# Final tiles of a MoE encoder layer: two choices stacked in one tile, the residual added on TensorE, the mean on ScalarE

## The diff under test

Each y tile in SBUF now holds 64 tokens: their first choices in partitions 0 to 63 and their second choices in partitions 64 to 127. A matrix of 128 rows and 64 columns, with one weight diagonal above the other, weighs and sums both choices in one matmul. The two halves of a 128-token tile go to the two halves of the PSUM partitions (two column groups). For ten of the twelve tiles `ALPHA * x1` is a matmul with a scaled identity into the same bank; for three of these it is done before y arrives, in place of 24 of the 44 small matmuls that fill the wait. For these ten, ScalarE takes the mean in a pass of its own over PSUM, and VectorE's first pass is left out. For tiles 5 and 8 VectorE adds x1 as before. The second pass is on VectorE for all tiles. All output stores are issued by SyncE, and each y load is split in two. The routing weights are moved to their new layout by four small DMAs during the expert stage.

```diff
-PE_TILES = (NT - 4, NT - 3)
+HP = P // 2
+VE_TILES = (5, 8)
+PE_AHEAD = (0, 2, 3)
...
-        diag = r.take("diag", [P, 2, NT, P])
+        diag = r.take("diag", [P, 2, NT, HP])
+        diag_x = r.take("diag_x", [P, P])
+        ident_2 = r.take("ident_2", [P, HP])
...
+                if q == 8 + N_EARLY:
+                    sp.wait_ge(S["tab_ready"], 6)
+                    for c in range(2):
+                        for h in range(2):
+                            sp.dma_start(wts_2[c * HP:(c + 1) * HP, h, :], wts[h * HP:(h + 1) * HP, c, :]).then_inc(S["w_moved"], 16)
...
-                    sp.wait_ge(S["y_summed"], 2 * (t - F_SLOTS + 1))
-                sp.dma_start(y0[s][:], y_d[bass.ds(t * P, P), :]).then_inc(y_loaded[Y_GROUP[t]], 16)
-                sp.dma_start(y1[s][:], y_d[bass.ds(T + t * P, P), :]).then_inc(y_loaded[Y_GROUP[t]], 16)
-            for t in range(NT - 2, NT):
+                    sp.wait_ge(S["y_summed"], t - F_SLOTS + 1)
+                for h in range(2):
+                    for c in range(2):
+                        sp.dma_start(y_half[s][h][c * HP:(c + 1) * HP, :], y_d[bass.ds(c * T + t * P + h * HP, HP), :]).then_inc(y_loaded[Y_GROUP[t]], 16)
+            for t in range(NT):
...
             for t in range(NT):
-                act.wait_ge(S["f_taken"], t + 1)
-                nc.scalar.activation(f_mean[:, t:t + 1], f_sum[:, t:t + 1], ACT.Copy, scale=-1.0 / D).then_inc(S["f_stats"], 1)
+                if t in VE_TILES:
+                    act.wait_ge(S["f_taken"], VE_TILES.index(t) + 1)
+                    nc.scalar.activation(f_mean[:, t:t + 1], f_sum[:, t:t + 1], ACT.Copy, scale=-1.0 / D).then_inc(S["f_stats"], 1)
+                    total = fin[t][:]
+                    out = squares[:]
+                else:
+                    act.wait_ge(S["y_summed"], t + 1)
+                    total = ps2[t % F_BANKS][:]
+                    out = halves(squares)
+                    nc.scalar.activation(halves(sums), total, ACT.Copy, scale=-1.0 / D, accum_out=f_mean[:, t:t + 1]).then_inc(S["f_stats"], 1)
                 act.wait_ge(S["f_stats"], 2 * t + 1)
-                nc.scalar.activation(squares[:], fin[t][:], ACT.Square, bias=f_mean[:, t:t + 1], accum_out=f_sqsum[:, t:t + 1]).then_inc(S["f_stats"], 1)
-                if t >= 3 and t - 3 not in PE_TILES:
-                    act.wait_ge(S["f_ready"], t - 2)
-                    f_store(t - 3)
...
+                nc.scalar.activation(out, total, ACT.Square, bias=f_mean[:, t:t + 1], accum_out=f_sqsum[:, t:t + 1]).then_inc(S["f_stats"], 1)
...
             for t in range(NT):
-                f_residual(t)
+                if t in VE_TILES:
+                    f_residual(t)
                 if t >= 1:
                     f_gain(t - 1)
-                if t >= 2 and t - 2 not in PE_TILES:
+                if t >= 2:
                     f_scale(t - 2)
...
-            warm(5, 44)
-
+            def x1_part(t):
+                for b in range(2):
+                    mm(ps[2 * (t % F_BANKS) + b][:], diag_x[:], fin[t][:, 512 * b:512 * (b + 1)], start=True, stop=False)
+
+            warm(5, 20)
+            pe.wait_ge(S["w_act"], 7)
+            pe.wait_ge(x1_loaded, 16 * NT)
+            for t in PE_AHEAD:
+                x1_part(t)
             for t in range(NT):
                 slot, bank = t % F_SLOTS, 2 * (t % F_BANKS)
...
                 if t >= F_BANKS:
-                    pe.wait_ge(S["f_taken"], t - F_BANKS + 1)
+                    u = t - F_BANKS
+                    if u in VE_TILES:
+                        pe.wait_ge(S["f_taken"], VE_TILES.index(u) + 1)
+                    else:
+                        pe.wait_ge(S["f_gained"], u + 1)
...
+                if t not in VE_TILES and t not in PE_AHEAD:
+                    x1_part(t)
+                pe.wait_ge(y_loaded[Y_GROUP[t]], 64 * Y_GROUP.count(Y_GROUP[t]))
                 for b in range(2):
                     n = slice(512 * b, 512 * (b + 1))
-                    mm(ps[bank + b][:], diag[:, 0, t, :], y0[slot][:, n], start=True, stop=False)
-                    mm(ps[bank + b][:], diag[:, 1, t, :], y1[slot][:, n], start=False, stop=True).then_inc(S["y_summed"], 1)
...
+                    for h in range(2):
+                        last = mm(ps[bank + b][h * HP:(h + 1) * HP, :], diag[:, h, t, :], y_half[slot][h][:, n], start=t in VE_TILES, stop=True)
+                last.then_inc(S["y_summed"], 1)
```

More of the change, by code:

```diff
@@ L323, in encoder @@
         gain = r.take("gain", [P, DQ])
+        wts_2 = r.take("wts_2", [P, 2, NT])
         assert r.at <= V0
@@ L334, in encoder @@
         low = F_SLOTS // 2
-        y0 = [r.take(f"y0_{s}", [P, D]) for s in range(low)]
-        y1 = [r.take(f"y1_{s}", [P, D]) for s in range(low)]
+        y_half = [[r.take(f"y{s}_{h}", [P, D]) for h in range(2)] for s in range(low)]
+        sums = r.take("sums", [P, D])
         squares = r.take("squares", [P, D])
@@ L339, in encoder @@
         r = Region(W0 + 48 * KB)
[L340 to L343, removed]
+        y_half += [[r.take(f"y{s}_{h}", [P, D]) for h in range(2)] for s in range(low, F_SLOTS)]
         assert r.at <= W0 + 96 * KB
[L345 to L348, removed]
+        assert V0 + 4 * KB * N_EARLY <= TOP0
         r = Region(TV0)
@@ L406, in encoder @@
             " idx_ready xe_made gu_done dn_done silu_made act_made ae_made gain_made y_ready y_idx"
-            " last_loaded y_summed f_taken f_stats f_rstd_made f_gained f_ready f_diag f_summed f_copied f_stored"
+            " last_loaded y_summed f_taken f_stats f_rstd_made f_gained f_ready f_stored w_moved"
             " dve_steps pool_steps dve_carrier pool_carrier"
@@ L671, in _ @@
                 if t >= F_SLOTS:
-                    sp.wait_ge(S["y_summed"], 2 * (t - F_SLOTS + 1))
-                sp.dma_start(y0[s][:], y_d[bass.ds(t * P, P), :]).then_inc(y_loaded[Y_GROUP[t]], 16)
-                sp.dma_start(y1[s][:], y_d[bass.ds(T + t * P, P), :]).then_inc(y_loaded[Y_GROUP[t]], 16)
-            for t in range(NT - 2, NT):
+                    sp.wait_ge(S["y_summed"], t - F_SLOTS + 1)
[3 more added lines that the diff above has]
+            for t in range(NT):
                 q = 0 if t < SEQ_TILES[0][1] else 1
                 for b in range(2 if t == NT - 1 else 1):
-                    sp.wait_ge(S["f_ready"], t - len(PE_TILES) + 1 + b)
+                    sp.wait_ge(S["f_ready"], t + 1 + b)
                     c = slice(512 * b, 512 * (b + 1)) if t == NT - 1 else slice(0, D)
@@ L1043, in make_diag @@
                 for t in range(first, end):
-                    for c in range(2):
-                        last = nc.scalar.activation(diag[:, c, t, :], ident[:], ACT.Copy, scale=wts[:, c, t:t + 1])
+                    for h in range(2):
+                        last = nc.scalar.activation(diag[:, h, t, :], ident_2[:], ACT.Copy, scale=wts_2[:, h, t:t + 1])
                 last.then_inc(S["w_act"], 1)
-            act.wait_ge(S["tab_ready"], 6)
+            act.wait_ge(S["w_moved"], 64)
             act.wait_ge(S["x1_stored"], 16 * NT)
@@ L1050, in _ @@
             act.wait_ge(S["ae_made"], SLOTS * quads)
+            nc.scalar.activation(diag_x[:], ident[:], ACT.Copy, scale=ALPHA).then_inc(S["w_act"], 1)
+            act.wait_ge(S["list_dve"], 7)
             make_diag(0, N_DIAG)
-            act.wait_ge(S["last_loaded"], 32)
-            nc.scalar.activation(bias_h[:], ln2_b[0:1, :], ACT.Copy).then_inc(S["w_act"], 1)
             make_diag(N_DIAG, NT)
-            def f_store(t):
-                q = 0 if t < SEQ_TILES[0][1] else 1
-                nc.scalar.dma_start(y_out[q][bass.ds((t - SEQ_TILES[q][0]) * P, P), :], fin[t][:]).then_inc(S["f_stored"], 16)
@@ L1061, in f_copy @@
[L1061 to L1067, removed]
-            for t in range(NT):
-                act.wait_ge(S["f_taken"], t + 1)
-                nc.scalar.activation(f_mean[:, t:t + 1], f_sum[:, t:t + 1], ACT.Copy, scale=-1.0 / D).then_inc(S["f_stats"], 1)
-                act.wait_ge(S["f_stats"], 2 * t + 1)
-                nc.scalar.activation(squares[:], fin[t][:], ACT.Square, bias=f_mean[:, t:t + 1], accum_out=f_sqsum[:, t:t + 1]).then_inc(S["f_stats"], 1)
-                if t >= 3 and t - 3 not in PE_TILES:
-                    act.wait_ge(S["f_ready"], t - 2)
-                    f_store(t - 3)
-                if t - 1 in PE_TILES:
-                    act.wait_ge(S["f_rstd_made"], t)
-                    nc.scalar.activation(diag_r[:, PE_TILES.index(t - 1), :], ident[:], ACT.Copy, scale=f_rstd[:, t - 1:t]).then_inc(S["f_diag"], 1)
@@ L1080, in _ @@
-            for t in PE_TILES:
-                f_copy(t)
+            for t in range(NT):
+                if t in VE_TILES:
[8 more added lines that the diff above has]
+                    nc.scalar.activation(halves(sums), total, ACT.Copy, scale=-1.0 / D, accum_out=f_mean[:, t:t + 1]).then_inc(S["f_stats"], 1)
+                act.wait_ge(S["f_stats"], 2 * t + 1)
```

(25 more changed lines are left out.)

## The computation

```python
x = layer_norm(ALPHA * x + g1 * mix, ln1_g, ln1_b)
h = x * (1 + sc2) + sh2
y = hierarchical_moe(h.reshape(bsz * s, d), ...)   # sum over the two chosen experts of weight * y
return layer_norm(ALPHA * x + g2 * y, ln2_g, ln2_b)

def layer_norm(x, g, b):
    xf = x.astype(jnp.float32)
    mu = jnp.mean(xf, axis=-1, keepdims=True)
    xc = xf - mu
    var = jnp.mean(xc * xc, axis=-1, keepdims=True)
    return (xc * lax.rsqrt(var + LN_EPS) * g + b).astype(x.dtype)
```

## Where the time went without the edit

| | |
|---|---|
| time, median of 3 runs | 1137.96 us (1136.25 to 1138.77) |
| profiled execution | 1136.91 us, its span 1135.2 us |
| granted TensorE clock, mean | 0.994 |
| TensorE busy, whole span | 98% |
| VectorE, ScalarE, GpSimd busy | 50%, 16%, 32% |
| first y load issued | 1077.04 us |
| first matmul of the final stage | 1082.85 us |

### Profiler output for the unedited kernel

One profiled execution on the slowest core, in us unless ns is written; L12 is line 12 of the kernel. 1 busy time (PEld: TensorE's weight loads), 2 busy tenths in 40 slices (PEclk: granted clock), 3 DMA queues, 4 the chain that ended last, 5 costly groups with the idle time before them and its releaser, 6 DMA issues.

```text
span 1135.2 us, 37044 instructions
## 1 busy us (share of the span) xinstructions
PE 1110.8 (98%) x15204; PEld 799.9 (70%) x15205; DVE 572.5 (50%) x1475; ACT 177.6 (16%) x373; POOL 362.2 (32%) x574
## 2 busy tenths in 40 slices
PE   8999999999999999899999999999999999999998
PEld 7889999998878777656666666666666666666643
DVE  3555355457899999743333333333333333333368
ACT  3331111123122222120000000000000000000234
POOL 0043331001000000044444444444444444444323
PEclk9999999999999999899999999999999999999999
DMA  9964231015522356999999867999979999399996
GB/s 308 333 186 150 77 109 42 19 43 162 174 105 112 113 185 236 405 374 412 412 393 413 339 270 311 413 415 412 414 312 415 410 414 415 126 385 413 365 398 265
DMA packets 105347, 319.41 MB, mean 281 GB/s; under 512 B 14475, under 2 KB 46363, under 8 KB 88902
## 3 DMA queue, kind: packets, MB, share of 16 engines
q1 hardware_dynamic: 91366, 288.08, 66.1%
q0 software_dynamic: 12480, 25.23, 6.1%
q10 hardware_dynamic: 1440, 5.24, 1.1%
HBM read 289.63 MB, written 33.61 MB: 285 GB/s over the span
## 4 chain that ended last, share of the span: by engine, by line
PE 79%; DVE 12%; DMA 3%; issue 2%; SPq 2%; ACT 1%; DVEq 0%; POOL 0%; POOLq 0%
PE banks L1968 34%; PE banks L1978 17%; PE banks L1624 4%; PE banks L1625 4%; PE banks L1626 4%; PE banks L1611 2%; PE banks L1613 2%; PE banks L1612 2%; DVE h L1329 2%; PE banks L2034 2%; PE banks L2035 2%; DVE h L1332 1%; DMA ada_raw<-in_w_ada 1%; PE banks L1671 1%; DMA sh2b<-mod_rows 1%
## 5 line engine op out<-in xcount | busy, mean ns | idle before, releaser
L1968 PE MATMUL banks<-gu,xT 128*32 128x256 f32 x7168 | 407.8, 379 | 2.8 <-DVE act_s L1507 1.8
L1968 PEld LDWEIGHTS banks<-gu,xT 128*32 128x32 f32 x7168 | 241.2, 110 | 148.7 <-DVE xT L1503 2.2
L1978 PE MATMUL banks<-dn,aT 128*32 128x256 f32 x3584 | 214.4, 379 | 1.4 <-DVE aT L1511 1.4
L1978 PEld LDWEIGHTS banks<-dn,aT 128*32 128x32 f32 x3584 | 120.6, 110 | 74.3 <-DVE aT L1511 1.8
L1503 DVE STREAM_TRANSPOSE xT<-xg 128x256 f32<-128x256 f32 x113 | 50.4, 446 | 235.4 <-PE banks L1968 235.4
L765 POOL DMA_INDIRECT xg<-h_rows,g_idx x116 | 127.8, 1102 | 120.8 <-POOL g_idx L762 96.5
L777 POOL DMA_INDIRECT y_rows<-y_sb,s_idx x112 | 114.1, 1019 | 112.8 <-POOL s_idx L773 98.8
L1023 ACT ACTIVATE act_s<-banks 128x128 f32<-128x128 f32 x112 | 31.0, 277 | 546.5 <-PE banks L1968 546.5
L1624 PE MATMUL banks<-hT_h,win_h 128*128 128x256 f32 x384 | 110.0, 286 | 2.0 <-ACT z2T L889 1.1
L1625 PE MATMUL banks<-hT_l,win_h 128*128 128x256 f32 x384 | 107.2, 279 | 0.0
L1626 PE MATMUL banks<-hT_h,win_l 128*128 128x256 f32 x384 | 107.2, 279 | 0.0
(11 more groups left out here) (287 smaller groups left out, 1309.6 us busy)
## 6 DMA issues: line engine op xcount, KB each, us to landing
gu<-in_w_gate_up SPq DMA_DIRECT2D x128, 1024.0 KB, 15.3
dn<-in_w_down SPq DMA_DIRECT2D x64, 1024.0 KB, 18.4
y<-y_rows SPq DMA_DIRECT2D x24, 512.0 KB, 12.9
ada_raw<-in_w_ada SPq DMA_DIRECT2D x20, 512.0 KB, 8.2
ada_raw<-in_w_ada SPq DMA_DIRECT2D x10, 1024.0 KB, 5.9
win_raw<-in_w_in SPq DMA_DIRECT2D x8, 768.0 KB, 9.0
h_rows<-h SPq DMA_DIRECT2D x12, 512.0 KB, 2.6
fin<-x_rows SPq DMA_DIRECT2D x12, 512.0 KB
```

The lines of the kernel that those rows point to most:

```text
L1968: last = mm(ps[2][g * RB:(g + 1) * RB, 0:2 * HQ], xT[:, k * RB:(k + 1) * RB], cols[:, g], start=k == 0, stop=k == KD - 1)
L1978: last = mm(ps[3][g * RB:(g + 1) * RB, 0:DQ], aT[:, k * RB:(k + 1) * RB], dn[s][:, k, g * DQ:(g + 1) * DQ], start=k == 0, stop=k == KE - 1)
```

## Measured

New time over old: 1.0117, so slower.

The kernel after takes 1150.78 us, the median of 4 runs (1150.43 to 1152.18), against 1138.18 us before (4 runs). The ratio is 1.0117, with a 95% interval of 1.0105 to 1.0130: slower by 12.6 us, where 1132.2 us was forecast. The span of the profiled execution goes from 1135.2 to 1148.7 us.

The account below looks back on a forecast made before the run. TensorE was taken to bound the last 58 us: its 41.4 us of matmuls become 32.7, 8.7 less, partly lost to y waits of about 3 us, with the tail kept. Span 1135.2 to about 1129.5 us; time 1132.2, range 1128.8 to 1136.5.

Parts of the forecast that it names:

- the rate of the y loads: Final stage: a tile's y, 1 MB, was taken to arrive at about 415 GB/s, some 2.5 us a tile.
- the forecast landing: Final stage, y loads: the y of tile 11, the last, was to land near 1111 us.
- y would become the limit: Final stage: y arrives too slowly for the shortened matmuls, so not all of the 8.7 us saved comes through.
- The feared way to slower: Final-stage TensorE: 64-column pairs do not overlap, 3.43 us a tile plus 12 us in-line x1, about 1149 us; slower had 0.09.
- the 5.8 forecast: Whole kernel: the gain forecast, with the span's end moving from 1135.2 to about 1129.5 us and the time 1132.2 us.
- the 1.72 forecast for each: Final-stage TensorE: about 1.72 us for a tile's y matmuls, and 1.72 us more where x1 is added in line.
- 9 y terms and 6 x1 terms: Final-stage TensorE: parts of the forecast sum 12 x 1.72 for y plus 7 x 1.72 for in-line x1, 32.7 us.
- about 3 was forecast: Final stage: TensorE waits about 3 us for the y of tiles 3 and 5 and ends near 1118.5 us.
- the tail after the last matmul: End of kernel: the tail keeps its 10.9 us, as a ScalarE pass over PSUM replaces VectorE's 1.24 us.
- its two passes: Final stage: ScalarE needs two passes, 2.6 us a tile, and keeps up.

## Looking back

### Why the prediction was wrong, and where it was right

**The main cause.** The change loads y in transfers that write only partitions 0 to 63 or only 64 to 127, and these stream at 232 GB/s where transfers over all 128 partitions stream at about 410. With the two choices put in alternate partitions instead, and with the same number, size, order and source rows of the loads, the changed kernel took 1134.0 us in place of 1150.8, at 410 GB/s: 16.8 us less. With the half-partition loads alone put into the kernel before, it took 1156.9 us in place of 1137.3, again at 232 GB/s; with each of its loads cut into even and odd partitions, as many transfers of the same size, 1140.3 us at 408 GB/s. Transfers of the same size to 64 neighbours across the middle, 32 to 95, ran at 362 GB/s in one execution, the slow start included. So size and number of the transfers are not the cause; the side of SBUF that a transfer lands on is.

The Trainium skill (SBUF — State Buffer, Door 1: The DMA port swizzle) says that partitions 0 to 63 reach only 8 of the 16 ports through which DMA enters SBUF, and 64 to 127 the other 8, so that 64 such partitions load no faster than 32. By that rule the traces agree: 232 GB/s on one side with 64, 248 with 32, 362 to 410 when a transfer touches both sides. No run here shows the ports themselves.

**The step that failed: the rate of the y loads.** The forecast said of a tile's y that it is 1 MB, "which at about 415 GB/s takes some 2.5 us". That rate came from loads over 128 partitions, and was carried over to loads over 64 though the diff showed the new range. It measured 232 GB/s, or 4.5 us a tile, and the y of tiles 9 and 10 landed at 1128.3 us, where even that of the last tile, 11, was to land near 1111. With alternate partitions the last load was issued at 1106.4 us and landed about 5 us later, which is the forecast landing: where the rate was as assumed, so was the landing. The forecast had seen that y would become the limit and still took its rate unexamined.

**Transfers in one queue did not make up for each other.** A transfer to the lower half is followed at once by one to the upper half, and one could hope that the two overlap and fill both sides. Together they moved 232 GB/s, not the 410 of transfers that touch both sides. How fast one side alone would stream, no run shows.

**What the wait cost further.** TensorE waited 17.1 us for y, against 5.4 us with alternate partitions. After four of its five waits, of 2.1 to 7.1 us, its granted clock was 0.55 to 0.58 (the lower level is 1.2 GHz of 2.4), and the tiles behind them took 3.2 to 3.4 us in place of 1.94. With alternate partitions a wait of 3.17 us was followed by the full clock; what decides it, no run here isolates. Waiting (11.7 us more) and the lowered clock (about 5.5 us over four tiles) make 17.2 us of the 18.0 us between the spans of the two layouts, 1148.7 and 1130.7 us.

**The feared way to slower did not happen.** It was that pairs of 64-column matmuls would not run side by side, with about 1149 us. The measured time is close to that number, but by another mechanism: the pairs do run side by side, at 1.94 us for a tile's four matmuls, where one after another they would take 3.43 us. A total that matches a rival is no proof of it; the row for that operation decides.

**What held.** With the loads in alternate partitions the change is faster, 1134.0 us where 1132.2 us was forecast, but by 3.3 us (from 1137.3 in the same session) and not the 5.8 forecast. Three terms were off there. Where y and x1 matmuls alternate, they take 1.87 and 1.91 us and not the 1.72 forecast for each; the last nine tiles took 28.1 us (1093.75 to 1121.83) where 9 y terms and 6 x1 terms of 1.72 us give 25.8. Behind its first tile TensorE waited 4.0 us for y (0.86 and 3.17; the 5.4 us above include 1.40 ahead of that tile) where about 3 was forecast. Against this, the tail after the last matmul was 8.9 us (1121.8 to 1130.7), not the 10.9 us of before, which the forecast had kept. ScalarE kept up with its two passes (1.12 and 1.11 us for the last tile), as forecast.

The Trainium skill (TensorEngine Tiling (Array Packing), Key Properties) says that changing the tiling mode drains TensorE. The trace agrees in direction: two y tiles in a row, with no x1 matmul between, take 3.58 us from their start to the next matmul, 0.16 us less than twice the 1.87 us of one, and no run isolates the switch.

### What to carry to other kernels

Before a load is split by partitions, ask on which side of partition 64 each piece lands: pieces that lie wholly on one side streamed at 232 to 248 GB/s here, pieces that touch both at 362 to 410 GB/s, and interleaving the two operands row by row needed only another order of the weights. Read the GB/s row and not the busy row: DMA showed full occupation at both rates. When a change takes work from the engine that sets the pace, its feed becomes the limit, so the rate of the feed in its new form is the first term to check, not the last.

### What the runs showed of the hardware that was not expected

- Successive transfers of 256 KB in one queue, to partitions 0 to 63 and 64 to 127 in turn, moved at 232 GB/s in total with the DMA share at 104%, and the same bytes to alternate partitions at 410 GB/s with 103%. A full DMA share told nothing of the rate.
- The issue of one such transfer took 0.60 us on SyncE with 0.04 us between, so 256 KB each 0.64 us, or 410 GB/s: with alternate partitions each load landed about 5 us after its issue, and issue and transfer ran level. What alternate partitions could carry with a faster issue, no run shows.
- After a wait of 2.0 us ahead of the first y tile, in the kernel before with its loads cut into even and odd partitions, TensorE's first matmul pairs took 1.65 and 1.71 us in place of 0.86, at a granted clock of 0.57 (1084.2 to 1088.2 us); in the kernel before, the wait there was 1.2 us and they took 1.10 and 0.86 us. Yet the changed kernel with alternate partitions waited 3.17 us in mid-stage and went on at the full clock, 1.94 us a tile.
